# Four of six query units as three fp32r products on rounded and remainder parts

## The edit

Four of the six q units (7 to 10) are computed as the later units are. ScalarE rounds hT to fp32r right behind its copy of unit 4, and the q units in quarters of two 256-column pieces, placed between its other copies. GpSimd subtracts the rounded part: hT in four pieces of 512 columns, a unit in eight of 256. The low part of a unit has a buffer for each ring slot, the high parts have two in turn. TensorE waits for GpSimd ahead of each of the four units, and issues three fp32r products for each float32 product before. Units 11 and 12 stay float32.

```diff
--- before.py
+++ after.py
@@ -44,6 +44,7 @@
 WPG_PIECES = 4
 LEVELS = 6
 LOW_PIECES = 4
+SPLIT_Q = 4
 
 Q_UNIT, K_UNIT, V_UNIT, GATE_UNIT, MERGE_UNIT, OUT_UNIT, UNITS = 7, 13, 19, 25, 33, 37, 41
 DECAY = 0.6065306597126334
@@ -99,6 +100,19 @@
             y_low_part = early.enter_context(nc.sbuf_tensor("y_low_part", [P, UNIT], F32R))
             early.enter_context(nc.sbuf_tensor("skipped_high", [P, yq_at - y_at - UNIT], F32))
             y_high_part = early.enter_context(nc.sbuf_tensor("y_high_part", [P, UNIT], F32R))
+        with ExitStack() as early:
+            skip = lambda name, n: early.enter_context(nc.sbuf_tensor(name, [P, n], F32))
+            rounded = lambda name, n: early.enter_context(nc.sbuf_tensor(name, [P, n], F32R))
+            skip("skipped_q0", 14336)
+            wq_parts_b = [rounded("wq_high_b0", UNIT // 2)]
+            skip("skipped_q1", 24576 - 14336 - UNIT // 2)
+            hq_high = rounded("hq_high", UNIT)
+            ring_low = [rounded(f"ring_low{i}", UNIT) for i in range(RING)]
+            skip("skipped_q2", yq_at - UNIT // 2 - DN)
+            wq_parts_b.append(rounded("wq_high_b1", UNIT // 2))
+            wq_high_a = rounded("wq_high_a", UNIT)
+            skip("skipped_q3", COLS - UNIT - yq_at - UNIT)
+            hq_low = rounded("hq_low", UNIT)
         with ExitStack() as early:
             early.enter_context(nc.sbuf_tensor("skipped_wpg", [P, GU1 + 2 * UNIT], F32))
             wpg_more = [early.enter_context(nc.sbuf_tensor(f"wpg_part{i}", [P, UNIT], F32R)) for i in range(2)]
@@ -250,16 +264,22 @@
         def low_ready(n):
 
             if n < K_UNIT + 2:
-                return "pool_low", n - K_UNIT + 1
+                return "pool_low", SPLIT_Q + 1 + n - K_UNIT + 1
             if n < GATE_UNIT + 2:
                 return "w_low", n - K_UNIT - 1
             if n < OUT_UNIT:
-                return "pool_low", 2 + n - GATE_UNIT - 1
+                return "pool_low", SPLIT_Q + 1 + 2 + n - GATE_UNIT - 1
             return "w_low", GATE_UNIT - K_UNIT + n - OUT_UNIT + 1
 
         def high_ready(n):
 
-            return n - K_UNIT + 1
+            return SPLIT_Q + 1 + n - K_UNIT + 1
+
+        def q_high(u, k):
+
+            if u % 2 == 0:
+                return wq_high_a.rearrange("p (k c) -> p k c", k=KD)[:, k]
+            return wq_parts_b[k // 4].rearrange("p (k c) -> p k c", k=KD // 2)[:, k % 4]
 
 
         PRODUCTS = ((0, 0), (1, 0), (0, 1))
@@ -586,9 +606,17 @@
                             pe.wait_ge(S("X_ready"), 1 + u)
                         else:
                             pe.wait_ge(S("proj_read"), n - 1)
-                    w = ring[n % RING].rearrange("p (k c) -> p k c", k=KD)
-                    m = mm(ps[:, (0, 1, 6, 7, 6, 7)[u], c * T:(c + 1) * T], w[:, k, c * P:(c + 1) * P], hT[:, k],
-                           start=k == 0, stop=k == KD - 1)
+                    o, cols = ps[:, (0, 1, 6, 7, 6, 7)[u], c * T:(c + 1) * T], slice(c * P, (c + 1) * P)
+                    if u < SPLIT_Q:
+                        if i == 0:
+                            pe.wait_ge(S("pool_low"), u + 2)
+                        w = q_high(u, k), ring_low[n % RING].rearrange("p (k c) -> p k c", k=KD)[:, k]
+                        h = [x.rearrange("p (k t) -> p k t", k=KD)[:, k] for x in (hq_high, hq_low)]
+                        for wp, hp in PRODUCTS:
+                            m = mm(o, w[wp][:, cols], h[hp], start=k + wp + hp == 0, stop=k == KD - 1 and hp == 1)
+                    else:
+                        w = ring[n % RING].rearrange("p (k c) -> p k c", k=KD)
+                        m = mm(o, w[:, k, cols], hT[:, k], start=k == 0, stop=k == KD - 1)
                     if i == 2 * KD - 1:
                         m.then_inc(S("unit_used"), 1)
                     q_mms[0] += 1
@@ -1090,10 +1118,26 @@
             a.wait_ge(S("cumx_ready"), 1)
             A(wexT, wexT, ACT.Exp, scale=-DECAY).then_inc(S("wex_ready"), 1)
             take_unit(4)
+            copy(hq_high[:, :], hT.rearrange("p k t -> p (k t)")).then_inc(S("w_high"), 1)
             a.wait_ge(S("headsum"), 1)
             A(alT.rearrange("p n t -> p (n t)"), ps[:, 5:7].rearrange("p b t -> p (b t)"), ACT.Sqrt, bias=eps[:, 2:3])\
                 .then_inc(S("kknorm"), 1)
+
+            def q_high_quarter(u, j):
+
+                n = Q_UNIT + u
+                a.wait_ge(S(f"unit_landed{n % RING}"), 16 * (n // RING) + 16)
+                whole = ring[n % RING].rearrange("p (k c) -> p k c", k=KD)
+                for k in range(2 * j, 2 * j + 2):
+                    ins = copy(q_high(u, k), whole[:, k])
+                if j == 3:
+                    ins.then_inc(S("w_high"), 1)
+
+            for j in range(4):
+                q_high_quarter(0, j)
             take_unit(5)
+            for j in range(4):
+                q_high_quarter(1, j)
             take_unit(6)
             for i, dst in enumerate((Btok, Ktok, Atok, Vtok)):
                 for t in range(NT):
@@ -1140,6 +1184,8 @@
                 take_first(0, l)
                 if l == 1:
                     take_q(0)
+                else:
+                    q_high_quarter(2, l - 2)
             take_inverse(0)
             take_M(1)
 
@@ -1156,6 +1202,8 @@
                 take_first(1, l)
                 if l == 1:
                     take_q(1)
+                else:
+                    q_high_quarter(3, l - 2)
             a.wait_ge(S("Y_out"), 1)
             copy(hT_parts[0], hT).then_inc(S("hT_high"), 1)
             take_inverse(1, lambda: deviation(0))
@@ -1366,9 +1414,33 @@
             Pg.memset(eps0, EPS).then_inc(S("filled"), 1)
             do(Pg.memset(shift[:, :, 0:1], 0.0))
             Pg.memset(Th.rearrange("p a n t -> p (a n t)"), 0.0).then_inc(S("filled"), 1)
+            def subtract_in_parts(low, whole, high, signal):
+
+                for j in range(LOW_PIECES):
+                    cs = slice(j * UNIT // LOW_PIECES, (j + 1) * UNIT // LOW_PIECES)
+                    ins = Pg.tensor_tensor(low[:, cs], whole[:, cs], high[:, cs].bitcast(F32), ALU.subtract)
+                    if j == LOW_PIECES - 1:
+                        ins.then_inc(S(signal), 1)
+                    else:
+                        do(ins)
+
+            def q_low(u):
+
+                g_.wait_ge(S("w_high"), u + 2)
+                low, whole = [x.rearrange("p (k c) -> p k c", k=KD) for x in (ring_low[(Q_UNIT + u) % RING], ring[(Q_UNIT + u) % RING])]
+                for k in range(KD):
+                    ins = Pg.tensor_tensor(low[:, k], whole[:, k], q_high(u, k).bitcast(F32), ALU.subtract)
+                ins.then_inc(S("pool_low"), 1)
+
+            g_.wait_ge(S("w_high"), 1)
+            subtract_in_parts(hq_low[:, :], hT.rearrange("p k t -> p (k t)"), hq_high[:, :], "pool_low")
+            q_low(0)
+            q_low(1)
             g_.wait_ge(S("ld_crw"), 16)
             g_.wait_ge(S("tok_out"), 8)
             for t in range(NT):
+                if t:
+                    q_low(2)
                 for l in range(1, LEVELS):
                     for g in range(2):
                         n = 2 * (LEVELS - 1) * t + 2 * (l - 1) + g
@@ -1379,16 +1451,7 @@
                         Pg.tensor_tensor(mlev[:, l % 2, 4 * g:4 * g + 4], M_sb[:, 4 * g:4 * g + 4],
                                          C("level")[:, l * P:(l + 1) * P].unsqueeze(1).broadcast_to([P, 4, P]), ALU.mult)\
                             .then_inc(S("mlev_ready"), 1)
-            def subtract_in_parts(low, whole, high, signal):
-
-                for j in range(LOW_PIECES):
-                    cs = slice(j * UNIT // LOW_PIECES, (j + 1) * UNIT // LOW_PIECES)
-                    ins = Pg.tensor_tensor(low[:, cs], whole[:, cs], high[:, cs].bitcast(F32), ALU.subtract)
-                    if j == LOW_PIECES - 1:
-                        ins.then_inc(S(signal), 1)
-                    else:
-                        do(ins)
-
+            q_low(3)
             g_.wait_ge(S("hT_high"), 1)
             subtract_in_parts(parts[1][:, :], hT.rearrange("p k t -> p (k t)"), parts[0][:, :], "hT_low")
             for n in range(K_UNIT, K_UNIT + 2):
@@ -1745,7 +1808,7 @@
 
             def wpg_low_part(j):
                 per = KD // WPG_PIECES
-                v.wait_ge(S("w_high"), UNITS - K_UNIT + j + 1)
+                v.wait_ge(S("w_high"), high_ready(UNITS) + j)
                 high, low = wpg_parts(j)
                 for kk in range(per):
                     ins = stt(low[:, kk], wpg_sb[:, per * j + kk], V("norm_ple", per * j + kk), high[:, kk].bitcast(F32),
```

## What the kernel has to compute

```python
h = rmsnorm(x, norm_mix[i])
proj = h @ w_in[i]
z_rwkv = token_shift(proj[..., :RWKV_COLS], rwkv_mu[i])
qkv = proj[..., RWKV_COLS:RWKV_COLS + ATTN_COLS]
...
y_a = rwkv7_time_mix(z_rwkv, ...)       # a chain of small products
y_b = dilated_mixture_attention(qkv, slopes)
```

## Baseline

| what | us |
|---|---|
| median of 3 runs | 657.44 |
| lowest, highest | 657.27, 657.83 |
| time of the profiled execution | 656.19 |
| its span in the trace | 654.4 |
| TensorE busy | 596.6 (91%) |
| VectorE busy | 268.6 (41%) |
| ScalarE busy | 225.5 (34%) |
| GpSimd busy | 103.3 (16%) |
| granted TensorE clock, mean share of full speed | 0.984 |

### One profiled run, no edit

One profiled execution on the slowest core, in us unless ns is written; L12 is line 12 of the kernel. 1 busy time (PEld: TensorE's weight loads), 2 busy tenths in 40 slices (PEclk: granted clock), 3 DMA queues, 4 the chain that ended last, 5 costly groups with the idle time before them and its releaser, 6 DMA issues.

```text
span 654.4 us, 9853 instructions
## 1 busy us (share of the span) xinstructions
PE 596.6 (91%) x4082; PEld 451.8 (69%) x4082; DVE 268.6 (41%) x434; ACT 225.5 (34%) x342; POOL 103.3 (16%) x81
## 2 busy tenths in 40 slices
PE   6999999999999999999999999799999997776895
PEld 5887789789889999988888987444434432322474
DVE  4259862643524544367652464511111111010273
ACT  2522324223202434445556643521212202101484
POOL 1000061150305100014547810000000000000000
PEclk9999999999999999999999999899999999897998
DMA  8533110010033857836251989989999999999901
GB/s 312 226 119 139 66 64 2 7 58 1 2 129 102 304 182 285 290 160 234 89 194 65 383 346 373 383 350 423 421 420 424 422 420 422 424 420 421 415 11 64
DMA packets 23076, 156.57 MB, mean 239 GB/s; under 512 B 2688, under 2 KB 2816, under 8 KB 4608
## 3 DMA queue, kind: packets, MB, share of 16 engines
q1 hardware_dynamic: 23040, 156.06, 60.6%
HBM read 155.00 MB, written 1.05 MB: 238 GB/s over the span
## 4 chain that ended last, share of the span: by engine, by line
PE 60%; SPq 16%; DVE 9%; DMA 6%; POOL 4%; issue 3%; ACT 2%; DVEq 0%; ACTq 0%
SPq L412 10%; PE ps L523 7%; SPq L420 5%; PE ps L785 5%; PE ps L819 5%; PE ps L776 4%; DMA mem_high<-wd 4%; PE ps L505 4%; PE ps L590 4%; PE ps L1039 3%; PE ps L905 3%; PE ps L965 3%; PE ps L672 3%; PE ps L656 3%; PE ps L942 2%
## 5 line engine op out<-in xcount | busy, mean ns | idle before, releaser
L1052 ACT ACTIVATE mem_low<-ps 128x512 f32<-128x512 f32 (+1 forms) x94 | 52.4, 587 | 147.6 <-PE ps L656 36.8
L1386 POOL TENSOR_TENSOR part<-mem_low,part 128x512 fp32r<-128x512 f32 x40 | 56.0, 1400 | 135.3 <-ACT part L1052 133.0
L965 PE MATMUL ps<-mem_low,mem_high 128*32 128x512 f32 x512 | 66.2, 645 | 10.2 <-DMA mem_low<-wgu 9.5
L819 PE MATMUL ps<-part 128*128 128x256 f32 x384 | 50.6, 287 | 0.8 <-ACT mem_high L1052 0.8
L819 PEld LDWEIGHTS ps<-part 128*128 128x128 f32 x384 | 47.3, 191 | 1.1 <-issue 1.0
L942 PEld LDWEIGHTS ps<-mem_high 128*128 128x128 f32 x264 | 32.4, 196 | 22.3 <-issue 22.3
L965 PEld LDWEIGHTS ps<-mem_low,mem_high 128*32 128x32 f32 x512 | 14.5, 113 | 46.6 <-issue 34.0
L1052 ACT ACTIVATE part<-mem_low 128x2048 fp32r<-128x2048 f32 x22 | 41.9, 1905 | 13.4 <-DMA mem_low<-stream 8.9
L1052 ACT ACTIVATE mem_high<-ps 128x512 f32<-128x512 f32 (+2 forms) x41 | 21.0, 512 | 73.7 <-PE ps L994 32.3
L1379 POOL TENSOR_TENSOR mem_low<-mem_low,mem_high 128x512 f32<-128x512 f32 x20 | 27.3, 1382 | 118.3 <-ACT mem_low L1052 109.1
L590 PE MATMUL ps<-mem_high,mem_low 128*128 128x256 f32 x192 | 45.6, 384 | 0.0
(11 more groups left out here) (260 smaller groups left out, 928.3 us busy)
## 6 DMA issues: line engine op xcount, KB each, us to landing
mem_low<-wgu SPq DMA_DIRECT2D x64, 1024.0 KB, 23.0
mem_low<-stream SPq DMA_DIRECT2D x41, 1024.0 KB, 5.0
mem_high<-wd SPq DMA_DIRECT2D x16, 1024.0 KB, 25.0
mem_low<-wd SPq DMA_DIRECT2D x16, 1024.0 KB, 21.3
mem_low<-wpg SPq DMA_DIRECT2D x4, 1024.0 KB, 25.9
mem_high<-crw SPq DMA_DIRECT2D x1, 1280.0 KB, 15.0
mem_low<-xT SPq DMA_DIRECT2D x4, 256.0 KB, 3.7
mem_low<-xtok SPq DMA_DIRECT2D x1, 1024.0 KB, 5.2
```

Of the source, the lines that this page charges most:

```text
L819: m = mm(ps[:, 6, c * T:(c + 1) * T], w_parts[part_slot(n)][wp][:, k, c * P:(c + 1) * P], hT_parts[hp][:, k], start=k + p == 0, stop=k == ...
L965: m = mm(ps[e * SLOTS:(e + 1) * SLOTS, 6], hg[:, k, e * SLOTS:(e + 1) * SLOTS], gu_w[q][j][e // 2][:, e % 2, k % 2], start=k == 0, stop=k ...
L1052: return A(o, i, ACT.Copy, scale=scale)
L1386: ins = Pg.tensor_tensor(low[:, cs], whole[:, cs], high[:, cs].bitcast(F32), ALU.subtract)
```

## Timing with the edit

The edit cost 0.91% of the run time.

The changed kernel takes 663.21 us, median of five runs (661.94 to 664.6), against 657.44 us before (five runs, 657.2 to 657.97). The ratio is 1.0091, with an interval from 1.0077 to 1.0106: it is slower by 5.8 us. That is beyond the forecast of 659.5 us and just outside its range, which ended at 663.0 us.

A forecast was written before the change was run, and what follows sets the result against it. TensorE, nearly always busy from 71.95 to 209 us, carries most of the chain, VectorE from 77.27 to 85.64 us. Sum: 657.4 - 2.3 + 4.5 + 0.4 - 0.4 = 659.6 us; predicted 659.5 us, from 655.3 to 663 us.

The forecast's parts named there:

- VectorE is slowed beside GpSimd and has little slack: VectorE's dense SBUF row, ending just ahead of TensorE's small products at 76.05 us: slower beside GpSimd, with 0.4 us of slack.
- the time that VectorE loses: VectorE's row beside GpSimd's early subtractions: half speed through about 9 us of overlap, some 4.5 us lost, all behind it moves.
- Where it falls: GpSimd's subtractions of hT, unit 0 and unit 1, some 5.3 us each, fall at about 55 to 76 us beside VectorE's row.
- the last two subtractions would cost nothing: GpSimd's last two subtractions, at about 110 and 165 us, fall where VectorE reads PSUM or is idle.
- The saving of 2.3 us: TensorE's query products: 0.07 us saved for each of 64, 4.5 us in all; perhaps 32 on the chain, 2.3 us.
- The reciprocal's start 0.4 us later: Rounding of hT on ScalarE puts off the square root, and with it the reciprocal at 56.81 us, by about 0.4 us.
- The strongest way to the other side: GpSimd's pieces fall mostly beside the reciprocal, row behind slowed under 1 us, saving remains: 655.5 us; faster given 0.25.

## Afterwards

### Why the prediction was too low: the price of an operation beside GpSimd

**The main cause.** The kernel is 5.8 us slower because the new subtractions on GpSimd hold up VectorE in a row of operations whose last one TensorE waits for, with 0.2 us to spare. VectorE's operations with two SBUF inputs became slower beside them, the first small products started at 83.21 us in place of 76.05 us, and all behind moved. With the three early subtractions alone taken away, and the new products and roundings kept, the kernel took 655.08 us, 0.9967 of the kernel before.

**That VectorE is slowed beside GpSimd and has little slack** was forecast, and is right. The slack was taken as 0.4 us; VectorE's row ended at 75.71 us, but TensorE starts about 0.15 us behind its end, so it was 0.2 us.

**The step that failed: the time that VectorE loses.** The prediction took half speed through about 9 us of overlap, 4.5 us. Measured were 3.8 us beside the subtraction of hT (5.89 us for four operations in place of 2.05 us) and 3.1 us beside that of unit 8, 6.9 us in all. The overlap lasted 5.6 + 11.3 = 16.9 us in place of 9 us, and VectorE ran at 0.59 of its speed through it. The overlap isn't a length of time fixed beforehand: GpSimd's pieces and VectorE's operations took turns, each GpSimd piece met one operation, and GpSimd was stretched too (eight pieces in 11.30 us in place of 5.71 us), so more operations fell beside it. The sum that fits counts pieces: 4 of 512 columns at 0.96 us and 8 of 256 at 0.35 to 0.41 us. With seven of the eight pieces of unit 8 left out exactly one operation stayed slow, and the kernel took 1.004 of the kernel before; with hT in pieces of 256 columns the four operations took 0.91 us each in place of 1.45 us.

**Where it falls.** The forecast placed the row of the contention at 55 to 76 us, and had the right three subtractions. Its overlap of 9 us is much less than the 16 us that it gave to the three, so it left room for pieces that cost nothing, but it did not say which. It was one of the three: beside the reciprocal, with a single input, the subtraction of unit 7 cost nothing (6.55 us with it and without). That the last two subtractions would cost nothing was right: they ran at 117.81 and 171.67 us, and the VectorE operations beside them, which read PSUM, took 0.69 us as before.

The Trainium skill, page "SBUF — State Buffer", section "Who interferes with whom", states that a VectorE instruction with two SBUF inputs contends with a GpSimd instruction that reads SBUF, and that one with at most one, outside the two-port modes, does not. The trace agrees: the reciprocal took 6.55 us beside GpSimd, as alone, and an operation with one input in PSUM and one in SBUF took 0.69 us beside a GpSimd operation, as all four of its line did:

```profile
94.32 1.35 POOL L1451 TENSOR_TENSOR mem_low<-mem_low,mem_high 128x512 f32<-128x512 f32 x1 [3.88 <-ACT mem_low L1080]
94.57 0.69 DVE L1567 TENSOR_TENSOR mem_low<-ps,mem_high 128x512 f32<-128x512 f32 x1
```

The same page of the Trainium skill states, in its section "SBUF: two separate sides", that the instruction that starts first has the shared ports for its whole length and the other is blocked. The turns agree with that; the measured waits are shorter than the instruction in the trace, 0.35 to 0.41 us for a piece of 0.72 us, and the measurement decides.

**The saving of 2.3 us** by the 64 shorter products, 32 of them on the chain, was forecast, and is what they give with TensorE at 2.4 GHz: 133.77 us between the first small products and the K units before, 131.48 us with the early subtractions out, where about 33 of the 64 lie on the chain. In the changed kernel they give only 0.3 us (133.48 us). There the granted clock fell to half (1.2 GHz) near 141 and 185 us, and eight matmuls that had taken 1.06 us took 1.61 us, sixteen 3.03 in place of 1.98 us. The two falls cost 2.0 us, and the prediction had no term for the clock: that is its second step that failed.

**The reciprocal's start 0.4 us later**, by the rounding of hT on ScalarE, was forecast; with the early subtractions out it showed alone, as 0.41 us of waiting. In the changed kernel the four operations ahead of the reciprocal end later still and hide it, so it adds nothing there.

**The sum again.** 657.4 - 2.3 + 6.9 - 0.2 = 661.8 us with the measured loss of VectorE in place of the forecast one, and 663.8 us with the 2.0 us of the clock; the median is 663.2 us. The loss on VectorE alone would have kept the time within the stated range. These terms come from one profiled execution each.

**The strongest way to the other side**, that the pieces fall mostly beside the reciprocal, did not come true: one subtraction of three did, and the row behind it lost 3.1 us in place of under 1 us.

**What stays open.** Why the clock fell where it did. With float32 products it did not fall at either place, but nor did it with the fp32r products and the early subtractions out, where TensorE was busy 4.72 of 8 us from 126 to 134 us and had the same three pauses (1.56, 0.5 and 1.2 us) as in the changed kernel ahead of its fall. So neither shorter filler nor these pauses alone are enough. The clock also varies between executions: the ten runs with unit 8 cut to one piece lie between 657.67 and 662.25 us, at mean clocks from 0.982 to 0.974, the slowest at the lowest. No run held the clock and changed the rest.

### What to carry to other kernels

Before work is given to an idle GpSimd, look at what VectorE does at that time: operations with two SBUF inputs each pay for a GpSimd piece that they meet, so count pieces and their length, not overlap, and place GpSimd's work beside operations with one input. Moving three subtractions onto the idle engine cost 7 us in a chain that had 0.2 us of slack, and the 2.3 us that they were to buy did not pay for it. If such pieces can't be moved, shorter ones cost each operation less, but more operations meet them.

### What the runs showed of the hardware

- One GpSimd subtraction delays one VectorE operation with two SBUF inputs: by 0.35 to 0.41 us for a piece of 256 columns (0.72 us alone), by 0.91 to 1.10 us for one of 512 (about 1.3 us alone). Both waits are shorter than the piece, by 0.2 to 0.4 us.
- GpSimd is held up in turn: its eight pieces took 1.41 us each on average between VectorE's operations (0.90 us beside an operation of 256 columns, 1.70 us beside one of 1024), and 0.72 us alone.
- TensorE's granted clock can fall with no long pause ahead. Of the changed kernel (columns: us, busy of PE, PEld, DVE, ACT, POOL, granted clock, DMA):

```profile
134.00:138.00 4.00, 2.76 (x22) 2.57 (x23) 3.83 (x6) 1.20 (x2) 1.82 (x2) 1.00 0.20 29
138.00:140.00 2.00, 0.81 (x8) 0.64 (x8) 1.60 (x2) 1.08 (x2) 2.00 (x2) 1.00 1.02 426
140.00:144.00 4.00, 4.00 (x22) 3.67 (x22) 1.10 (x2) 0.00 (x0) 3.24 (x3) 0.57 0.05 20
```

TensorE was busy 3.57 of the 6 us ahead of the fall, its longest pauses were 1.56 us, up to 134.73 us, and 1.2 us, and the clock was low just when it was fully busy again.

- Three fp32r matmuls of 128 x 128 by 256 columns take 0.35 us where one float32 product takes 0.43 us: nine of them in 1.06 us on the chain of the changed kernel against the six instructions of three float32 products in 1.30 us before.
